# Other places for the score and output copies of VectorE, and for the attention products of TensorE, in a decoder layer's main loop

## The edit

On VectorE, in every pass but the first, the predicated copy of the scores moves from behind the evacuation of accumulator 1 to ahead of it and ahead of the product of h with the gelu, which is now a function of its own (`rg_tail_ha`). The two output copies move from behind the convolution: the first to just after the evacuation, the second to between the second and third convolution steps. On TensorE the output products of the two half sets of heads follow contraction steps 4 and 5 of the second unit instead of steps 3 and 4. No instruction that computes is added or taken away.

```diff
@@ TensorE, second unit of the pass
-                    3: [lambda: O_pair(0, sb6)], 4: [lambda: O_pair(1, sb7)],
+                    4: [lambda: O_pair(0, sb6)], 5: [lambda: O_pair(1, sb7)],
                     6: [lambda: dS_piece(sb6, n, PAIR, 0)], 7: [lambda: dS_piece(sb7, n, PAIR, 1)]})
@@ VectorE
                 nc.vector.tensor_copy(col(hco, m, HW, HW), xc[:, NT - 1:C]).then_inc(h_step, 1)
+
+            def rg_tail_ha(m):
                 dve.wait_ge(gelu_ready, m + 1)
+                dve.wait_ge(h_step, 4 * m + 3)
                 nc.vector.tensor_tensor(gy, xc, gy, ALU.mult).then_inc(ha_ready, 1)
@@ VectorE, rg_body
                 if not first:
                     rg_tail_h(j - 1)
+                    scores(n, PAIR)
+                    rg_tail_ha(j - 1)
                     dve.wait_ge(xc_step, 4 * j)
                     dve.wait_ge(rgo_kept, j)
                     dve.wait_ge(xbias_ready, j)
                 evacuate(U_RG, 2, j, 1, ext[:, 3:3 + C])
-                scores(n, PAIR)
+                if first:
+                    scores(n, PAIR)
                 c0 = NMETA + PAIR * j
+                o_copy(n, PAIR, c0, 0, sb6)
 
                 dve.wait_ge(xbias_ready, j + 1)
                 dve.wait_ge(acc_free[1], G_RG[1] + 2 * j + 1)
                 for t in range(3):
+                    if t == 2:
+                        o_copy(n, PAIR, c0, 1, sb7)
                     dve.wait_ge(xc_step, 4 * j + t)
...
                 nc.vector.tensor_copy(col(rgo, j, RGW, RGW), ext[:, C + 3 - RGW:C + 3]).then_inc(rgo_kept, 1)
-                o_copy(n, PAIR, c0, 0, sb6)
-                o_copy(n, PAIR, c0, 1, sb7)
                 state(n, PAIR, 0, sb6)
```

More of the change, by code:

```diff
@@ L1368, in _ @@
             rg_tail_h(NPAIR - 1)
+            rg_tail_ha(NPAIR - 1)
             dve.wait_ge(orinv_ready, NPAIR + 2)
```

## What the kernel has to compute

```python
# GLA, per chunk: masked scores, output, state
A = jnp.where(mask, jnp.einsum('bhncd,bhnsd->bhncs', qd, kd), 0.0)
o = jnp.einsum('bhncs,bhnse->bhnce', A, v)
dS = jnp.einsum('bhncd,bhnce->bhnde', ke, v)
S = decay * S + dS                       # from chunk to chunk
o = o + jnp.einsum('bhncd,nbhde->bhnce', qd, S_starts)
# RG-LRU
xc = b + sum_j xx[:, j:j + T] * w[j]     # causal convolution, 4 taps
h = scan(a * h + sqrt(1 - a * a) * (i * xc))
ya = einsum(h * gelu(rg_y), w_branch_a)
```

## Where the time went without the edit

| | before |
|---|---|
| time, median of 3 runs | 1990.11 us (1988.91 to 1990.44) |
| span of the profiled execution | 1984.4 us |
| TensorE matmul busy | 1932.3 us (97%) |
| VectorE busy | 911.0 us (46%) |
| ScalarE busy | 422.9 us (21%) |
| GpSimd busy | 702.0 us (35%) |
| chain of waits that ended last, share of TensorE | 92% |
| the loop, 240 to 585 us: TensorE, VectorE, ScalarE busy | 323.8, 261.1, 175.2 of 345.0 us |
| mean granted TensorE clock in the loop | 0.96 |

### One profiled run, no edit

The page is one execution under the profiler, slowest core; times in us unless marked ns, Lnnn a source line. Parts: engine busy times, 40 slices in busy tenths (PEclk is TensorE's granted clock), DMA queues, the critical chain, the costliest instruction groups (busy, mean ns, idle before and its releaser), DMA issues.

```text
span 1984.4 us, 29047 instructions
## 1 busy us (share of the span) xinstructions
PE 1932.3 (97%) x11890; PEld 1904.1 (96%) x11890; DVE 911.0 (46%) x918; ACT 422.9 (21%) x480; POOL 702.0 (35%) x324
## 2 busy tenths in 40 slices
PE   7999999999999999999999999999999999999997
PEld 6999888888889999999999999999999999999997
DVE  5211277877865311141234455536253535354546
ACT  4000154555532100020021221101010201010115
POOL 2333222322234333343443333334333333333353
PEclk9999999999999999999999999999999999999999
DMA  5221123222211111131122111111111111111112
GB/s 191 86 89 43 44 97 110 77 90 77 77 68 49 49 47 42 56 127 42 42 80 103 55 43 43 54 43 43 44 54 43 43 44 53 44 43 43 54 51 87
DMA packets 48167, 127.38 MB, mean 64 GB/s; under 512 B 6952, under 2 KB 19880, under 8 KB 48080
## 3 DMA queue, kind: packets, MB, share of 16 engines
q1 hardware_dynamic: 27744, 88.52, 13.5%
q10 hardware_dynamic: 20352, 37.78, 5.4%
HBM read 108.23 MB, written 18.31 MB: 64 GB/s over the span
## 4 chain that ended last, share of the span: by engine, by line
PE 92%; DVE 4%; issue 3%; ACT 1%; DMA 0%; DVEq 0%; SPq 0%
PE acc L399 84%; PE acc L576 1%; PE acc L737 1%; PE small L496 1%; PE small L499 1%; DVE rg_xc_h L1307 1%; PE small L508 1%; DVE rg_xc_h L1304 1%; PE small L471 0%; DVE rg_ext L1129 0%; PE small L737 0%; PE small L589 0%; DVE gla_bc_keT L1194 0%; DMA x_in<-in_x 0%; PE small L515 0%
## 5 line engine op out<-in xcount | busy, mean ns | idle before, releaser
L366 POOL TENSOR_TENSOR w_hi<-w_raw,ones 128x1024 fp32r<-128x1024 f32 x149 | 288.0, 1933 | 1232.2 <-PE acc L399 1220.5
L399 PE MATMUL acc<-xn_hi,w_hi 128*128 128x350 f32 x2520 | 558.9, 330 | 15.2 <-DVE xn_lo L1117 11.2
L399 PE MATMUL acc<-xn_lo,w_hi 128*128 128x350 f32 x2520 | 546.7, 325 | 0.0
L399 PE MATMUL acc<-xn_hi,w_lo 128*128 128x350 f32 x2520 | 544.1, 324 | 0.0
L399 PEld LDWEIGHTS acc<-xn_hi,w_hi 128*128 128x128 f32 x2520 | 430.4, 191 | 21.0 <-issue 13.1
L399 PEld LDWEIGHTS acc<-xn_lo,w_hi 128*128 128x128 f32 x2520 | 432.7, 190 | 0.0
L399 PEld LDWEIGHTS acc<-xn_hi,w_lo 128*128 128x128 f32 x2520 | 432.1, 190 | 0.0
L368 POOL TENSOR_TENSOR w_lo<-w_raw,w_hi 128x1024 fp32r<-128x1024 f32 x149 | 384.3, 2579 | 11.7
L1502 DVE TENSOR_TENSOR residual<-acc,residual 128x1050 f32<-128x1050 f32 x56 | 70.0, 1250 | 117.0 <-PE acc L399 117.0
L1473 DVE SCALAR_TENSOR_TENSOR tmp<-val_ext,ffn_params,tmp 128x1040 f32<-128x1040 f32 x48 | 98.1, 2044 | 39.8 <-ACT tmp L1049 37.0
L1473 DVE SCALAR_TENSOR_TENSOR gate_conv<-gate_ext,ffn_params,gate_conv 128x1040 f32<-128x1040 f32 x48 | 92.1, 1920 | 41.0 <-ACT gate_conv L1043 38.1
(11 more groups left out here) (218 smaller groups left out, 2089.4 us busy)
## 6 DMA issues: line engine op xcount, KB each, us to landing
w_raw<-in_w SPq DMA_DIRECT2D x153, 512.0 KB, 3.4
ha_scratch<-rg_gelu_ha ACTq DMA_DIRECT2D x8, 525.0 KB, 3.6
h<-ha_scratch ACTq DMA_DIRECT2D x8, 525.0 KB, 6.3
residual<-in_x ACTq DMA_DIRECT2D x8, 525.0 KB, 6.4
gla_qk_pair<-qk_scratch ACTq DMA_DIRECT2D x8, 512.0 KB, 5.8
smp_v_rows<-smp_v_scratch ACTq DMA_DIRECT2D x8, 512.0 KB, 6.5
out_gla_sample<-smp_state ACTq DMA_DIRECT2D x8, 512.0 KB, 3.8
smp_state<-in_gla_state ACTq DMA_DIRECT2D x7, 512.0 KB, 5.1
```

The source lines that it names most:

```text
L366: nc.gpsimd.tensor_tensor(whi[s], raw[s], one, ALU.mult).then_inc(w_hi_done[s], 1)
L399: mm = nc.tensor.matmul(accv[g][:, n], w[s][:, t * P:(t + 1) * P], x[:, n * NW:(n + 1) * NW], start=a, stop=z)
```

## On the chip

The edit saved 1.3% of the run time.

| | before | after |
|---|---|---|
| time, median | 1990.01 us (4 runs, 1988.91 to 1990.44) | 1963.81 us (4 runs, 1962.27 to 1966.85) |
| ratio to before | | 0.9870, 95% interval 0.9857 to 0.9884 |
| span of the profiled execution | 1984.4 us | 1960.4 us |
| first gate product of the first pass to that of the last, over 7: mean pass | 43.09 us | 39.76 us |
| TensorE's wait for the masked scores | 21.2 us in 7 passes | none |

The kernel is 26.2 us (1.3%) faster. In the two profiled executions the span is 24.0 us shorter, and the passes hold nearly all of it: 7 x (43.09 - 39.76) = 23.3 us. Outside them little moves: the first gate product starts at 265.07 and 265.04 us, and from that of the last pass to the end it is 1417.7 us before (566.73 to 1984.4) and 1417.0 after (543.39 to 1960.4).

What follows compares the result with a forecast made beforehand. The prediction took TensorE to bound the kernel where the change acts. Its terms, -31 us at stake plus 7 x 0.8 us coming back, summed to about -25 us: 1965 us, range 1953 to 1977.

Steps and rivals of the forecast that it cites:

- What was at stake: TensorE's waits for the masked scores, 21.2 us in seven passes, plus 7 x 1.4 at lower clock: at least 31 us.
- The wait goes away: Ahead of the first attention product, scores copied 2.33 us earlier, asked for 1.5 later, against 3.0 of wait: 0.8 spare.
- What comes back: About 1 us of TensorE wait in each pass, summed as 7 x 0.8 us, too short to cost the clock much.
- a ring of VectorE and ScalarE: This ring gets only some 3.5 us shorter a pass by estimate, TensorE's own pass some 4.5.
- The way to slower: Second output copy 3 us late for the last state product, clock lost, gates 1 us later: near 1997 us; slower 0.03.

## Review

### Why the prediction was right, and where it was not

The time came where it was forecast, 1963.8 us against 1965, in a range of 1953 to 1977. What the wait and its clock cost was right in kind and close in size; what was to come back was wrong in its cause and too small, so the closeness of the time is in part luck. The steps:

**What was at stake: right, a little low.** The forecast took the 21.2 us that TensorE waited for the masked scores and added at least 1.4 us a pass at the lower clock, 31 us in all. The clock cost 11.8 us: the one pass before the change that had its clock up after the wait took 41.42 us, the mean pass 43.09. Together 33 us. This is the main cause of the gain: TensorE no longer stands still for 3.0 us ahead of the first output product, and so its clock no longer falls from 2.4 to 1.2 GHz behind that gap. Moving only the products on TensorE by one contraction step cut the wait to 1.6 us, kept the clock at 1.00 and alone brought the kernel to 1966.6 us, 23 of the 26 us by the medians, 19.9 of the 24.0 by the spans of the profiled executions.

The clock's cost is not the same in every execution. Over 14 executions of the kernel before, timed beside the others, the mean granted clock of the span lay between 0.989 and 0.984 and the time between 1986.4 and 1994.9 us, longer where the clock was lower; the profiled one was at 0.989. This suggests that 11.8 us is the cost in a cheap execution and that the median one pays somewhat more. How much is not shown, as only one was profiled.

Which gaps cost clock is told by these runs. The clock fell in six of seven passes after a gap of 3.0 us (granted 0.61 to 0.82 over the 8 us behind it). After 2.6 us it fell in the changed kernel once, did not when that kernel was run again, and fell in two of six passes with VectorE's output copies left in their place. After 1.6 us, with the scores copy or the products moved alone, it never fell. The Trainium skill (TensorE: Matmul & The Clock Gate, Part 1: The HAM clock gate) says that the lower clock is the default and that activity releases it; the trace agrees, with the fall only after gaps, and the clock at 1.00 in the loop with the products or the scores copy moved alone.

**The wait goes away: right.** The scores copy was to come 2.33 us earlier and be asked for 1.5 us later, against 3.0 us of wait, and the trace after the change has no such wait, with 0.4 us to spare where 0.8 was forecast. Each of the two alone left a part: 0.7 us with the copy moved alone, 1.6 us with the products moved alone.

**What comes back: the cause was wrong, and the size too small.** The forecast had 0.8 us a pass come back (it wrote about 1 us ahead of its sum), since the product of h with the gelu, now later, and VectorE's two output copies, now ahead of the end of the convolution and of the second evacuation, would lengthen a ring of VectorE and ScalarE, in which each waits for what the other did in this pass or the last. It held that this was too short to cost clock. What came back was 10 us instead of 5.6, and by another way. TensorE finishes the unit earlier against VectorE, GpSimd's split of the next weights into high and low parts starts on that finish, and VectorE's sum of the squares, which reads two operands from SBUF, now runs into it: 1.7 to 2.2 us where it was 0.68. Five passes lose 1.1 us, one 4.6 us with a fall of the clock. With the split held back until the sum was done, and VectorE's order unchanged, the kernel took 1953.9 us, 9.9 us less than the changed kernel. With the same hold on the kernel that has only the products moved, where the sum took 0.69 us anyway, nothing changed (1966.3 against 1966.6 us). So the new order of VectorE was not too long; the collision was the cost, and without it TensorE waited for nothing in the loop but one 0.3 us.

The Trainium skill (SBUF — State Buffer, Who interferes with whom) states that a VectorE instruction with two SBUF inputs and a GpSimd instruction that reads SBUF exclude each other, and that the one that starts second is blocked to the end of the first. The trace agrees: the split ran from 463.91 to 465.80, the sum, issued at 464.62, ended at 466.35, 0.55 us after the split's instruction; by itself it takes 0.68. VectorE's evacuation, with one operand in PSUM, took 1.24 us beside the split as ever.

**The way to slower: did not occur, but is real.** It was feared that a late output copy would make TensorE wait 3 us ahead of its state products. In the changed kernel the copies are in time. With the copies left in their old place and the rest of the change made, TensorE waited for the first copy in seven passes, 2.6 us in six and 1.9 in one, and the kernel took 1973.2 us, 9.3 us more. The moves of VectorE therefore belong together: added to the later products without the output copies, the early scores copy made the kernel 6.6 us slower (1973.2 against 1966.6), and with them some 3 us faster (1963.2 against 1966.3), or 12.4 us faster with the split held back on both sides (1953.9 against 1966.3). The output copies moved without the scores copy were not run.

So the forecast time came out with two terms too small that partly cancel: the stake by 2 us, what comes back by 4.4. Their sum was -25 us; the passes of the profiled executions give -23 and the medians -26, so the forecast lies between the two and neither bears out its terms one by one.

### What to carry to other kernels

A gap of TensorE is priced with the clock that it costs behind itself: here each 3.0 us of wait cost 4.7 us, and halving it to 1.6 us brought the whole clock back, so taking 1.4 us from the gap shortened the mean pass by 2.8 us. The cheapest cure here was to put the waiting product one piece of ready work later. When a change speeds up one engine, look at what starts on its finish: here GpSimd's weight split moved ahead of a VectorE instruction on the critical path and took 10 us back, until it was made to wait for that instruction.

### What the runs showed that had not been expected

- A VectorE `tensor_tensor` of 128x512 with both operands in SBUF took 0.68 us by itself and 1.7 to 2.3 us when a GpSimd `tensor_tensor` of 128x1024 had started ahead of it. Which of the two started first was settled by well under a microsecond: before the change the sum ended at 523.10 and the split began at 523.18.
- The length of a gap alone did not settle whether the clock fell. A gap of 2.6 us was followed by the lower clock in one pass of the changed kernel (granted 0.67) and not when the same kernel was run again (1.00), and with the output copies left in place it was in two passes of six. The same gap of 3.0 us left one pass at 41.42 us and another at 44.26.
- Which of two instructions starts first, by 0.1 us, goes with what a pass loses. In one pass of the changed kernel VectorE's copy of 128x13 elements ahead of the state update started 0.09 us behind GpSimd's split and took 1.90 us; in the other passes it started ahead of the split and took 0.17. That put the sum behind the split's second half, which ended at 385.89: the sum ended at 386.44, again 0.55 us later, and TensorE waited 2.6 us. When the kernel was run again the same happened in another pass, with 1.90, 2.24 and 2.6 us. That holding the split back cures it is shown; why so small a copy is held up is not.
